# Choice and experts joined into one stage, fourteen of sixteen token lists made inside the expert loop, and residual rows loaded ahead of the last stage

## The edit

- The choice runs inside the buffers of the experts stage. While it runs, SyncE loads the first three weight chunks, ACT makes the first three high parts, DVE three low parts, and POOL gathers the rows of expert 0.
- In the search, the affinities are transposed once, so that one comparison with a summed output gives the count of a partition; two small matmuls per round add up the partitions of the same expert. The candidate is updated in two operations in place of three. The thresholds are transposed back at the end. The payload is split on POOL.
- A list is made by one DVE comparison of all tiles against 128 slots and two multiplications that put the payload into a lower and an upper half; 17 matmuls (before: 33) give the list. Lists 0 and 1 are made in the choice; lists 2 to 15 are made in the loop, that of expert e + 2 while expert e runs, in unused columns of the bank `ex_Y`.
- At the end of the last expert, SyncE loads 15 of the 17 tiles of `x1` into buffers that have come free. The last stage loads only `ff` (eight buffers) and the other two tiles of `x1`; the sum overwrites the `x1` rows and is stored from there. POOL treats the statistics of two tiles at once.

```diff
+def list_marks(nc, dve, L, n):
+
+    if not (isinstance(n, int) and n == 0):
+        dve.wait_ge(L.s_l, n)
+    nc.vector.tensor_tensor(L.OH[:, :, :], L.slot[:, :].unsqueeze(1).to_broadcast([P, TILES, P]),
+                            of_expert(L.spot, n).to_broadcast([P, TILES, P]), ALU.is_equal)
+    pay = L.pay[:, :, n:n + 1, :] if isinstance(n, int) else L.pay[:, :, bass.ds(n, 1), :]
+    pay = pay.rearrange("p t e n -> p t (e n)")
+    for h, op in ((0, ALU.is_lt), (1, ALU.is_ge)):
+        last = nc.vector.scalar_tensor_tensor(out=L.halves[:, :, h, :], in0=of_expert(L.place, n).to_broadcast([P, TILES, L.NP]),
+                                              scalar=P + 0.5, in1=pay, op0=op, op1=ALU.mult)
+    last.then_inc(L.s_oh, 1)
+
+
+def list_products(nc, pe, L, pl, n):
+
+    pe.wait_ge(L.s_oh, n + 1)
+    if not (isinstance(n, int) and n == 0):
+        pe.wait_ge(L.s_got, n)
+    for t in range(LAT_TILES):
+        nc.tensor.matmul(pl[:, 0:2 * L.NP], L.OH[:, t, :], L.halves[:, t, :, :].rearrange("p h n -> p (h n)"),
+                         start=(t == 0), stop=(t == LAT_TILES - 1), skip_group_check=True)
+    nc.tensor.matmul(pl[:, 2 * L.NP:3 * L.NP], L.OH[:, CTX_TILE, :], L.halves[:, CTX_TILE, 0, :],
+                     start=True, stop=True, skip_group_check=True).then_inc(L.s_l, 1)
+
+
+def list_decode(nc, dve, g, L, pl, n):
+
+    dve.wait_ge(L.s_l, n + 1)
+    nc.vector.tensor_copy(L.got[:, :, :], pl[:, 0:3 * L.NP].rearrange("p (h n) -> p h n", n=L.NP)).then_inc(L.s_got, 1)
+    dve.wait_ge(L.s_got, n + 1)
+    nc.vector.scalar_tensor_tensor(out=of_expert(g.rows, n), in0=L.got[:, :, 1:2], scalar=float(P), in1=L.got[:, :, 0:1],
+                                   op0=ALU.mult, op1=ALU.add)
+    nc.vector.tensor_reduce(of_expert(g.gatev, n), L.got[:, :, 2:L.NP], AX.X, ALU.add).then_inc(L.s_le, 1)
+
...
+                load(sp)
+                sp.wait_ge(s_clear, 1)
                 sp.dma_start(ff_d.rearrange("(t p) d -> p t d", p=P), zero[:, :].unsqueeze(1).to_broadcast([P, TILES, D])).then_inc(s_zo, 16)
                 sp.wait_ge(s_zo, 16)
...
+                nc.gpsimd.tensor_copy(L.pay[:, :, :, 2], g.aff[:, :, :]).then_inc(s_pay, 1)
+                pool.wait_ge(s_pay, 1)
...
+                pool.wait_ge(s_pay, 3)
+                nc.gpsimd.tensor_tensor(L.pay[:, :, :, 4], rest[:, :, :], L.pay[:, :, :, 3], ALU.subtract).then_inc(s_pay, 1)
+                pool.wait_ge(L.s_le, 1)
+                pool.wait_ge(s_zo, 16)
+                gather(pool)
...
+                for i in range(2):
+                    nc.tensor.transpose(pt[:, i * P:(i + 1) * P], g.aff[:, 8 * i:8 * i + 8, :].rearrange("p t e -> p (t e)"), g.ident[:, :])
+                nc.tensor.transpose(pt[0:E_N, 2 * P:3 * P], g.aff[:, CTX_TILE, :], g.ident[:, :]).then_inc(s_sp, 1)
+                for r in range(BITS):
+                    for i in range(2):
+                        pe.wait_ge(s_m, 2 * r + i + 1)
+                        last = nc.tensor.matmul(pc[:, 2 * i:2 * i + 2], alike[:, i].rearrange("p t e -> p (t e)"), part[:, i, :],
+                                                start=True, stop=True, skip_group_check=True)
+                    last.then_inc(s_cnt, 1)
+                pe.wait_ge(s_wide, 1)
+                nc.tensor.transpose(pt[:, 0:P], wide[:, 0, :], g.ident[:, :])
+                nc.tensor.transpose(pt[:, P:P + E_N], wide[0:E_N, 1, :], g.ident[0:E_N, 0:E_N]).then_inc(s_back, 1)
...
-                for r in range(BITS + 1):
-                    pe.wait_ge(s_m, r + 1)
-                    for t in range(LAT_TILES):
-                        nc.tensor.matmul(pc[:, 0:E_N], one[:, :], mask[:, t, :], start=(t == 0), stop=(t == LAT_TILES - 1),
-                                         skip_group_check=True)
-                    nc.tensor.matmul(pc[:, E_N:2 * E_N], sixteen[:, :] if r < BITS else one[:, :], mask[:, CTX_TILE, :], start=True,
-                                     stop=True, skip_group_check=True).then_inc(s_cnt, 1)
...
+                for n in range(2):
+                    list_products(nc, pe, L, pl, n)
+
+            @block.scalar
+            def _(act):
+                for u in range(3):
+                    high(act, u)
...
+                def count(i):
+                    f, (n, c) = cand[:, :].bitcast(F32), ((P, slice(0, 2 * P)), (E_N, slice(2 * P, 3 * P)))[i]
+                    v = spread[0:n].rearrange("p i t -> p (i t)")[:, c]
+                    nc.vector.tensor_scalar(over[0:n, c], v, f[0:n, i:i + 1], 0.0, ALU.is_ge, ALU.add,
+                                            accum_out=part[0:n, i, 0:1]).then_inc(s_m, 1)
+
+                nc.vector.memset(cand[:, :], 1 << (BITS - 1))
...
                 for r in range(BITS):
-                    bit = 1 << (BITS - 1 - r)
-                    link(nc.vector.tensor_scalar(cand[:, :], thr[:, :], bit, None, ALU.bitwise_or))
-                    if r >= 1:
-                        dve.wait_ge(s_cnt, r)
-                    compare(mask, cand, ALU.is_ge).then_inc(s_m, 1)
+                    bit, following = 1 << (BITS - 1 - r), (1 << (BITS - 1 - r)) >> 1
+                    count(0)
+                    count(1)
                     dve.wait_ge(s_cnt, r + 1)
 
-                    link(nc.vector.tensor_scalar(inc[:, :], pc[:, 0:2 * E_N], CAP_LAT - 0.5, float(bit), ALU.is_ge, ALU.mult))
-                    link(nc.vector.tensor_tensor(thr[:, :], thr[:, :], inc[:, :], ALU.bitwise_or))
+                    link(nc.vector.tensor_scalar(cut[:, :], pc[:, 0:4:2], CAP_LAT - 0.5, float(bit), ALU.is_lt, ALU.mult))
+                    link(nc.vector.scalar_tensor_tensor(out=cand[:, :], in0=cut[:, :], scalar=following, in1=cand[:, :],
+                                                        op0=ALU.bitwise_or, op1=ALU.bitwise_xor))
...
-                link(nc.vector.tensor_copy(pay[:, :, :, 2], g.aff[:, :, :]))
...
+                dve.wait_ge(s_pay, 4)
+                list_marks(nc, dve, L, 0)
+                low(dve, 0)
+                list_decode(nc, dve, g, L, pl, 0)
+                list_marks(nc, dve, L, 1)
+                low(dve, 1)
+                list_decode(nc, dve, g, L, pl, 1)
+                low(dve, 2)
...
+def experts(nc, g, a, gates, x1_d, xn_d, ff_d, out):
...
+        def gather(pool, e):
+            nc.gpsimd.tensor_copy(sel_in[:, 0:2], g.rows[:, 0:2, e])
+            nc.gpsimd.tensor_copy(sel_in[0:CAP_CTX, 2:3], g.rows[0:CAP_CTX, 2:3, e]).then_inc(s_si, 1)
+            pool.wait_ge(s_si, e + 1)
+            for i in range(3):
+                n = P if i < 2 else CAP_CTX
+                dst = XG[:, i, :] if i < 2 else XC[0:CAP_CTX, :]
+                pool.indirect_dma_start(dst, None, xn_d, bass.IndirectOffsetOnAxis(ap=sel_in[0:n, i:i + 1], axis=0)).then_inc(s_g, 16)
+
+        choose(nc, g, ff_d, L, XC, s_zero, first_loads, first_high, first_low, lambda pool: gather(pool, 0))
...
+        pl = Y[0][:, CAP:CAP + 3 * L.NP]
...
-            with eng.Fori(2, E_N - 1) as e:
+            with eng.Fori(2, E_N - 2) as e:
                 body(e, False, False)
+            body(E_N - 2, False, False)
             body(E_N - 1, False, True)
...
+                sp.dma_start(G2[:, :, :], gates[1].partition_broadcast(P)).then_inc(s_g2, 16)
+                for i in range(LOADS):
+                    sp.wait_ge(s_low, UNITS * (E_N - 1) + 2 * (CHUNKS - LOADS + i) + 2)
+                    sp.dma_start(W[:, i, :].rearrange("p (t d) -> p t d", d=D),
+                                 x1_d[4 * i * P:4 * (i + 1) * P, :].rearrange("(t p) d -> p t d", p=P)).then_inc(s_x1[i], 16)
+                sp.wait_ge(s_tx, KD * E_N)
+                t = 4 * LOADS
+                sp.dma_start(XG[:, :, :], x1_d[t * P:(t + 2) * P, :].rearrange("(t p) d -> p t d", p=P)).then_inc(s_x1[LOADS], 16)
+                sp.dma_start(XC[:, :], x1_d[(t + 2) * P:(t + 3) * P, :]).then_inc(s_x1[LOADS], 16)
...
+                        if f == 5 and lists_left(e):
+                            list_products(nc, pe, L, pl, e + 2)
...
+                        if d == 0 and lists_left(e):
+                            pe.wait_ge(L.s_got, e + 3)
...
+                        if f == 3 and lists_left(e):
+                            list_marks(nc, dve, L, e + 2)
+                        if f == 6 and lists_left(e):
+                            list_decode(nc, dve, g, L, pl, e + 2)
...
+        finish(nc, x1_d, ff_d, out, m, G2, s_g2, x1, s_x1, ff, YR, xs[:, :, :].rearrange("p k c -> p (k c)")[:, 0:D])
...
+            for t in range(TILES):
+                if t >= R:
+                    sp.wait_ge(s_t, t - R + 1)
+                sp.dma_start(ff[:, t % R, :], ff_d[t * P:(t + 1) * P, :]).then_inc(s_in[t % R], 16)
+                if t == R:
+                    for i in (TILES - 2, TILES - 1):
+                        sp.dma_start(x1(i), x1_d[i * P:(i + 1) * P, :]).then_inc(s_late, 16)
...
+            for t in range(TILES + LEAD):
+                if t < TILES:
```

(19 more changed lines are left out.)

## The program it belongs to

```python
def _expert_choice_ffn(u, w_router_l, w_gate_l, w_up_l, w_down_l):
    B, N, D = u.shape                       # N = 2048 or 128, D = 1024
    cap = EC_CAPACITY_FACTOR * N // N_EXPERTS
    aff = jax.nn.softmax(jnp.einsum('bnd,de->ben', u, w_router_l).astype(jnp.float32), axis=1)
    gate, idx = lax.top_k(aff, cap)
    xs = jax.vmap(lambda ub, ib: ub[ib])(u, idx)
    hid = jax.nn.silu(jnp.einsum('becd,edf->becf', xs, w_gate_l)) * jnp.einsum('becd,edf->becf', xs, w_up_l)
    out = jnp.einsum('becf,efd->becd', hid, w_down_l) * gate[..., None].astype(u.dtype)
    return jax.vmap(lambda ob, ib: jnp.zeros((N, D), ob.dtype).at[ib.reshape(-1)].add(ob.reshape(-1, D)))(out, idx)
...
        ff = _expert_choice_ffn(u, w_router[l], w_gate[l], w_up[l], w_down[l])
        x = x + g2 * rms_norm(ff, norm_post_ffn[l])
```

## Baseline

| what | value |
| --- | --- |
| median of 3 runs | 3191.61 us (3189.83 to 3192.04) |
| the profiled execution: own time, span | 3186.92 us, 3185.2 us |
| mean granted TensorE clock | 0.926 of full speed |
| busy share of the span: PE, DVE, ACT, POOL | 87%, 58%, 38%, 24% |
| HBM read, written | 404.96 MB, 122.52 MB |

### Its profile

How to read it: one execution, slowest core, us unless ns; L and a number is a source line. 1 busy time by engine, 2 the same in 40 slices (tenths; PEclk the granted TensorE clock), 3 DMA queues, 4 the chain that set the end, 5 groups by cost and what they waited for, 6 DMA issues and landing times. The chain is left out here.

```text
span 3185.2 us, 53293 instructions
## 1 busy us (share of the span) xinstructions
PE 2786.6 (87%) x20047; PEld 2492.8 (78%) x20047; DVE 1835.1 (58%) x3831; ACT 1205.8 (38%) x2126; POOL 758.5 (24%) x1204
## 2 busy tenths in 40 slices
PE   6999999877999797869994299999999999999980
PEld 2888788666777576748883289999999999999970
DVE  6665533225555597945545766666666666666635
ACT  3622133223555443423330044444444444444422
POOL 4243000006554355810010001111111111111111
PEclk8999999997999898969995589999999999999995
DMA  7377622429887312133323255666665566665528
GB/s 291 95 244 226 205 95 97 166 71 203 195 192 160 101 60 87 68 113 118 114 97 126 83 184 187 188 193 195 193 189 186 186 187 194 195 195 187 186 55 349
DMA packets 325567, 514.01 MB, mean 161 GB/s; under 512 B 57818, under 2 KB 215650, under 8 KB 323842
## 3 DMA queue, kind: packets, MB, share of 16 engines
q1 hardware_dynamic: 293042, 410.18, 40.7%
q0 software_dynamic: 20256, 67.65, 7.9%
q10 hardware_dynamic: 12096, 33.94, 2.8%
HBM read 404.96 MB, written 122.52 MB: 166 GB/s over the span
## 5 line engine op out<-in xcount | busy, mean ns | idle before, releaser
L2702 DVE TENSOR_TENSOR ex_wlow<-ex_w,ex_whigh 128x2048 fp32r<-128x2048 f32 x192 | 440.0, 2292 | 144.3 <-ACT ex_whigh L2642 144.3
L2642 ACT ACTIVATE ex_whigh<-ex_w 128x2048 fp32r<-128x2048 f32 x192 | 367.0, 1912 | 247.2 <-DMA ex_w<-in_w_up 141.5
L2521 POOL DMA_INDIRECT ff_rows<-ex_YR,ex_sel_out x32 | 82.3, 2572 | 1036.0 <-DVE ex_YC L2694 1031.1
L2529 PE MATMUL ex_G<-ex_xs_high,ex_whigh 128*128 128x272 f32 x1024 | 301.3, 294 | 2.3 <-DVE ex_xs_low L2686 2.3
L2529 PE MATMUL ex_Y<-ex_hs_high,ex_whigh 128*128 128x272 f32 x1024 | 301.2, 294 | 0.0
L2531 PE MATMUL ex_G<-ex_xs_high,ex_wlow 128*128 128x272 f32 x1024 | 297.7, 291 | 0.0
L2529 PE MATMUL ex_U<-ex_xs_high,ex_whigh 128*128 128x272 f32 x1024 | 296.8, 290 | 0.0
L2531 PE MATMUL ex_U<-ex_xs_high,ex_wlow 128*128 128x272 f32 x1024 | 296.4, 289 | 0.0
L2531 PE MATMUL ex_Y<-ex_hs_high,ex_wlow 128*128 128x272 f32 x1024 | 296.3, 289 | 0.0
L2530 PE MATMUL ex_G<-ex_xs_low,ex_whigh 128*128 128x272 f32 x1024 | 295.7, 289 | 0.0
L2530 PE MATMUL ex_U<-ex_xs_low,ex_whigh 128*128 128x272 f32 x1024 | 294.9, 288 | 0.0
(11 more groups left out here) (387 smaller groups left out, 7334.6 us busy)
## 6 DMA issues: line engine op xcount, KB each, us to landing
ex_w<-in_w_gate SPq DMA_DIRECT2D x64, 1024.0 KB, 5.3
ex_w<-in_w_up SPq DMA_DIRECT2D x64, 1024.0 KB, 7.7
ex_w<-in_w_down SPq DMA_DIRECT2D x64, 1024.0 KB, 7.0
hg_rows<-hg_pool_rows SPq DMA_DIRECT2D x68, 256.0 KB, 2.9
hp_w<-in_ada_w SPq DMA_DIRECT2D x64, 256.0 KB, 3.8
at_k_high<-key_parts SPq DMA_DIRECT2D x64, 256.0 KB, 4.1
hg_pool_rows<-hp_res ACTq DMA_DIRECT2D x34, 384.0 KB, 2.5
hp_w<-in_w_in SPq DMA_DIRECT2D x48, 256.0 KB, 3.1
```

The source lines that it names most:

```text
L2521: pool.indirect_dma_start(ff_d, bass.IndirectOffsetOnAxis(ap=sel_out[0:n, i:i + 1], axis=0), src, None, compute_op=ALU.add).then_inc(s_sc, 16)
L2529: nc.tensor.matmul(out, wh, xh, start=start, stop=False)
L2642: nc.scalar.activation(h, v, ACT.Copy).then_inc(s_high, 1)
L2702: nc.vector.tensor_tensor(l, v, h, ALU.subtract).then_inc(s_low, 1)
```

## Expected

It took a DVE chain to bound the choice, DMA the hand-over and last stage, TensorE the experts. Gains 16 + 5 + 44 + 13 - 10 + 17 + 2 = 87 us gave 3104 us, range 3082 to 3126.

## On the chip

The edit saved 2.7% of the run time.

The changed kernel takes 3100.9 us (median of 4 runs, 3095.59 to 3111.05) against 3190.72 us of the kernel before in the same measurements. The ratio is 0.9727, with a 95% interval of 0.9703 to 0.975: 87 us, or 2.7%, faster (the two medians lie 89.8 us apart). The profiled execution took 3095.59 us, with a span of 3093.9 us and a mean granted TensorE clock of 0.941 (before: 0.926).

The account below looks back on a forecast made before the run.

Parts of the forecast that it names:

- The lists, 44 us forecast: Making token lists in the choice: only two remain, with three low parts about 15 us in place of 59; 44 us go.
- The lists inside the experts, 10 us back forecast: Fourteen lists moved into the experts: DVE has room, TensorE pays about 0.7 us each, so 10 us come back.
- The feared slower case: In 14 experts, marks and decoding delay DVE's low parts, TensorE stalls over 7 us each, about 100 us: 3205 us; slower 0.02.
- The search, 16 us and 5 us more forecast: Threshold search in the choice: 16 us from shorter rounds, about 5 more from constants and gates, net of turning thresholds back.
- The first term: 30 search rounds: each loses one long DVE link and 17 matmuls, 1.35 us in place of 1.9, so 16 us.
- The second term: Search: not waiting for constants and splitting gates on GpSimd, about 5 us, net of turning back the thresholds.
- The hand-over, 13 us forecast: 34 us between choice and TensorE's work: weights and gather are already there, cold transposes remain; 13 us go.
- The last stage, 17 us and 2 us forecast: Last stage: a third of the traffic leaves, DVE's passes become the limit beside DMA; 17 us go, 2 with a stage boundary.
- The 66.0 us: Idle time ahead of the last stage's 17 squares, read as that stage waiting for DMA.

## Review

### Why the prediction was right in the total and off in some of its terms

The forecast was 3104 us, from a sum of 87 us; measured were 3100.9 us against 3190.72 us, 87 us less by the ratio. The terms are judged by stretches, the times between two marked instructions in one profiled execution of each kernel; from the last write of the affinities to the end these add up to 89.1 us.

**The main cause.** Four stretches that stood one behind another on the path to the end became shorter, and the largest part was the making of fourteen of sixteen token lists on DVE between the search and the experts. Lists took 57.6 us before and take 12.7 us now, with three low parts of weights between them. With all sixteen lists put back into the choice and nothing else changed, the kernel gave back 40.5 us by the stretches (3145.49 us in all, beside 3194.0 us of the kernel before). In the experts the fourteen lists cost 7.1 us: TensorE was busy the whole time there, and DVE was not (778 of 1190 us).

**The lists, 44 us forecast.** 44.9 us measured. The reasoning held: DVE was the chain there (busy 57.17 of 59 us), and two lists with three low parts take 12.7 us, not 15 us. The list maker itself was not the gain: in the choice the new one takes 3.8 us a list, the old one 3.6 us (57.6 us over 16).

**The lists inside the experts, 10 us back forecast.** 7.1 us came back, half a microsecond per list; with the lists out of the loop the experts fell by 7.7 us. The term was the right one, sized 0.7 us a list in place of 0.5. DVE had the room that was read from the windows: busy 778 of 1190 us, and TensorE never waited for marks. The feared slower case, DVE late by over 7 us per expert, did not occur.

**The search, 16 us and 5 us more forecast.** The first term came out at about 14.2 us: 29 rounds from the first count to the last took 54.9 us before and 41.2 us after, so a round fell from 1.893 to 1.421 us, where 1.35 us had been estimated. As forecast, a link of DVE and the burst of 17 matmuls are gone. But the two comparisons became longer: from the start of the first to TensorE's work on the result of the second it takes 0.80 us (1725.98 to 1726.78 us), against 0.57 us before (1692.26 to 1692.83 us). Whether the estimate allowed for that is not on record. One round in the timeline of the changed kernel (start, us, engine, line, operation):

```profile
1725.98 0.48 DVE L2420 TENSOR_SCALAR_CACHE_REDUCE ch_over<-ch_spread,ch_cand 128x256 bf16<-128x256 f32 x1
1726.39 0.09 DVE L2420 DVE_READ_ACCUMULATOR ch_over<-ch_spread,ch_cand 128x1 bf16 x1
1726.39 0.33 DVE L2420 TENSOR_SCALAR_CACHE_REDUCE ch_over<-ch_spread,ch_cand 16x128 bf16<-16x128 f32 x1
...
1726.78 0.10 PEld L2369 LDWEIGHTS ch_pc<-ch_part,ch_alike 128*128 128x128 bf16 x1 [0.15 <-DVE ch_over L2420]
1727.01 0.16 DVE L2437 TENSOR_SCALAR ch_cut<-ch_pc 128x2 int32<-128x2 f32 x1 [0.28 <-PE ch_pc L2369]
1727.20 0.16 DVE L2438 SCALAR_TENSOR_TENSOR ch_cand<-ch_cut,ch_cand 128x2 int32<-128x2 int32 x1
```

The second term, 5 us for the constants and for splitting the gates on GpSimd, is the step that failed: together the two were worth nothing. The wait for constants delayed only the first round. Its first count came 5.6 us after the affinities before and comes 3.9 us after them now, and of these 1.7 us the turning back of the thresholds takes 1.4 us. The four splitting operations had run on DVE while TensorE made the second prefix sum, which DVE had to wait for in any case: they ended 0.4 us after that sum (at 1752.13 us, the sum at 1751.72 us), so they were busy time almost wholly in the shadow of another engine. In the changed kernel DVE has nothing to do there and waits for the sum, and one more small operation follows; from the thresholds to the marks it took 7.9 us before and takes 8.1 us now. Timelines of both kernels (start, us, engine, line, operation, idle before): the first count and the splitting before, then the same two places in the changed kernel.

```profile
1689.04 0.60 PE L2307 MATMUL ch_pc<-ch_mask,ch_one 128*128 128x16 bf16 x16 [5.96 <-POOL ch_before L2298]
1689.70 0.19 DVE L2360 TENSOR_SCALAR ch_inc<-ch_pc 128x32 int32<-128x32 f32 x1 [2.87 <-PE ch_pc L2309]
...
1749.57 0.54 DVE L2375 CAST ch_pay<-affinities 128x272 bf16<-128x272 f32 x1
...
1751.22 0.91 DVE L2378 TENSOR_TENSOR ch_pay<-ch_place,ch_pay 128x272 bf16<-128x272 f32 x1
1752.17 0.44 DVE L2381 SCALAR_TENSOR_TENSOR ch_place<-ch_pp,ch_chosen 128x272 f32<-128x272 f32 x1
...
1685.81 0.16 DVE L2437 TENSOR_SCALAR ch_cut<-ch_pc 128x2 int32<-128x2 f32 x1 [0.28 <-PE ch_pc L2369]
...
1735.62 0.44 DVE L2459 SCALAR_TENSOR_TENSOR li_place<-ch_pp,ch_chosen 128x272 f32<-128x272 f32 x1 [2.18 <-PE ch_pp L2387]
```

From the affinities to the marks the whole gain is 13.9 us, not 21.

**The hand-over, 13 us forecast.** 15.1 us measured. With the first weights loaded after the choice again, the kernel gave back 14.0 us by the stretches (3119.34 us in all), so the reading that weights set the start holds. Not foreseen: 4.7 us of the remaining 16.9 us are the gather of expert 0, which now ends the choice. The experts begin 5.5 us after DVE's last operation in the choice, with TensorE waiting for the gathered rows. With all lists in the choice, where the gather had time, they begin 0.8 us after it, and the hand-over takes 12.2 us; from there to the first product it is 11.5 us in both. Timeline of the changed kernel (start, us, engine, line, operation, idle before):

```profile
1750.73 0.86 POOL L2541 DMA_INDIRECT ex_XC<-xn_rows,ex_sel_in  x1 [0.30 <-issue]
1755.09 0.37 SPq L2518 DMA_DIRECT2D ex_w<-in_w_gate  x1
1755.10 0.29 PEld L2650 LDWEIGHTS ex_T<-ident,ex_XG 128*128 128x128 f32 x2 [9.66 <-DMA ex_XC<-xn_rows,ex_sel_in]
```

**The last stage, 17 us and 2 us forecast.** 21.3 us for the stage and 0.9 us for its boundary were measured. The mechanism held: with the residual rows loaded inside the stage again, and all eight buffers kept, it took 69.6 us in place of 53.7 us, so 16 of the 21.3 us are the traffic and not the depth of the ring. The stage moved 27.8 MB before (373 GB/s over 74.6 us) and moves 18.9 MB now (352 GB/s over 53.7 us), and DVE's two passes set the pace, 2.53 us a tile. The 66.0 us that the forecast read as waiting for DMA are too much for the stage itself: 26.71 us of them lie ahead of the first square, which began at 3117.22 us, and 19.7 us of these passed before the stage's first load at 3110.18 us. Why the term was 4 us short is not shown by a run. The 5.4 us between that run and the kernel before (69.6 and 75.0 us) fall together with the gate rows, which no longer load in this stage (26.7 MB with the residual rows back, against 27.8 MB before), and with a first tile that DVE takes up 5.7 us after the first load, against 9.3 us before.

So the total is right with one step wrong: the search was over-counted by 7 us, and the lists, the loop, the hand-over and the last stage with its boundary were under-counted by 1, 3, 2 and 3 us. That these errors nearly cancel is luck; that the lists, the weights and the traffic of the last stage are where the gain lies is not.

### What to carry to other kernels

Look for the engine that is idle in the stage that another engine fills, and move a serial preparation there: fourteen lists left a stage in which DVE was the chain, and cost half a microsecond each in the one where TensorE was. Before counting a removed operation as a gain, see what its engine waits for next; work done while a needed result was still under way is free already. Where transfers were busy nearly all the time (DMA share 0.93 to 0.96), twice the buffers here only lengthened each landing, from about 10 to about 19 us at 373 and 384 GB/s; what helped was to move bytes to a stage that had room.

### What the runs showed of the hardware that was not expected

A small copy on GpSimd stood still for the length of a DVE operation. In the choice the copy of two columns of row numbers began at 1742.27 us, 0.15 us after DVE had begun a comparison with both inputs in SBUF, and took 2.31 us; in the hand-over it took 0.18 us. Timeline of the changed kernel (start, us, engine, line):

```profile
1742.12 2.41 DVE L2277 TENSOR_TENSOR li_OH<-li_slot,li_spot 128x2176 bf16<-128x2176 bf16 x1
1742.27 2.31 POOL L2535 COPY ex_sel_in<-chosen_rows 128x2 int32<-128x2 int32 x1 [51.78 <-DVE chosen_gates L2306]
...
1764.28 0.18 POOL L2535 COPY ex_sel_in<-chosen_rows 128x2 int32<-128x2 int32 x1 [12.69 <-PE ex_T L2650]
```

The Trainium skill, "SBUF — State Buffer", section "Who interferes with whom", says that a DVE instruction with two SBUF inputs contends with a GpSimd instruction that reads SBUF, calls the port pair that the two share "an exclusive lock", and lets the order of issue decide which of them is blocked. The trace agrees, the copy ending at 1744.58 us, 0.05 us after the comparison. In the experts the same copy takes 1.84 us on average (1.61 us before), and TensorE doesn't stand still for it. In the choice it delays the gather of expert 0. The two larger gathers behind it were issued in 3.03 and 2.07 us beside DVE's low parts, against 1.13 and 0.95 us with the first weights loaded after the choice, where no low parts run beside them. How much of the 4.7 us that the gather costs in the hand-over comes from these two was not measured by itself.
